# Sharing the left-over moves of the down groups, a later gelu, and a quarter of y on GpSimd

**Profiler page.** One profiled execution on the slowest core, in us unless ns is written; L12 is line 12 of the kernel. 1 busy time (PEld: TensorE's weight loads), 2 busy tenths in 40 slices (PEclk: granted clock), 3 DMA queues, 4 the chain that ended last, 5 costly groups with the idle time before them and its releaser, 6 DMA issues.

```text
span 2815.6 us, 45170 instructions
## 1 busy us (share of the span) xinstructions
PE 2783.5 (99%) x15887; PEld 2543.8 (90%) x15887; DVE 1783.7 (63%) x2583; ACT 1398.4 (50%) x2249; POOL 138.2 (5%) x136
## 2 busy tenths in 40 slices
PE   9999999999999999999999999999999999999997
PEld 8999999888888888888899999998888888888886
DVE  7666645676466755676866666447674567646665
ACT  5343334665445454545544443446655454545554
POOL 0000021000000000002200000220000000000013
PEclk9999999999999999999999999999999999999999
DMA  6444344454444444444444444444444444454442
GB/s 238 139 146 145 125 150 146 143 164 136 163 149 150 148 157 156 142 159 141 143 146 149 139 144 142 148 141 149 156 148 151 156 142 164 136 170 142 156 145 105
DMA packets 120782, 420.17 MB, mean 149 GB/s; under 512 B 13688, under 2 KB 19840, under 8 KB 120576
## 3 DMA queue, kind: packets, MB, share of 16 engines
q1 hardware_dynamic: 120128, 418.45, 45.3%
q10 hardware_dynamic: 576, 0.66, 0.1%
HBM read 412.92 MB, written 6.14 MB: 149 GB/s over the span
## 4 chain that ended last, share of the span: by engine, by line
PE 95%; ACT 2%; DVE 2%; issue 1%; DMA 0%; POOL 0%; ACTq 0%; DVEq 0%; POOLq 0%
PE gb L528 32%; PE gb L488 29%; PE gb L538 21%; PE ab L498 9%; PE ab L563 3%; ACT work L1021 2%; PE ab L576 1%; ACT w_hi L876 1%; DVE work L1242 0%; DVE x L1255 0%; DMA x<-in_x 0%; DVE x L1248 0%; PE ab L754 0%; DVE x L1257 0%; DVE work L1944 0%
## 5 line engine op out<-in xcount | busy, mean ns | idle before, releaser
L1218 DVE TENSOR_TENSOR w_lo<-raw,w_hi 128x1024 fp32r<-128x1024 f32 x767 | 945.8, 1244 | 710.6 <-ACT w_hi L876 707.4
L876 ACT ACTIVATE w_hi<-raw 128x1024 fp32r<-128x1024 f32 x769 | 811.5, 1058 | 1012.3 <-PE gb L488 452.1
L528 PE MATMUL gb<-a,w_hi 128*128 128x512 f32 x2816 | 684.5, 390 | 0.0
L488 PE MATMUL gb<-a,w_hi 128*128 128x320 f32 x2800 | 625.3, 312 | 2.1 <-DVE x L1257 1.5
L528 PEld LDWEIGHTS gb<-a,w_hi 128*128 128x128 f32 x2816 | 525.1, 188 | 106.3
L488 PEld LDWEIGHTS gb<-a,w_hi 128*128 128x128 f32 x2800 | 467.5, 188 | 5.0 <-issue 2.1
L488 PE MATMUL gb<-a,w_lo 128*128 128x320 f32 x1400 | 432.9, 309 | 0.0
L1021 ACT ACTIVATE work<-work 32x128 f32<-32x128 f32 x1088 | 335.2, 308 | 186.1 <-DVE work L1242 173.2
L538 PE MATMUL gb<-a,w_lo 128*128 128x320 f32 x2816 | 426.9, 309 | 0.0
L538 PEld LDWEIGHTS gb<-a,w_lo 128*128 128x128 f32 x2816 | 419.8, 188 | 6.9
L528 PE MATMUL gb<-b,w_hi 128*128 128x512 f32 x1408 | 344.1, 392 | 6.6 <-DVE x L1257 6.6
(11 more groups left out here) (199 smaller groups left out, 1664.2 us busy)
## 6 DMA issues: line engine op xcount, KB each, us to landing
raw<-in_weights SPq DMA_DIRECT2D x769, 512.0 KB, 3.4
out_y<-work SPq DMA_DIRECT2D x4, 640.0 KB, 3.0
out_c<-work SPq DMA_DIRECT2D x8, 257.0 KB, 4.8
x<-in_x SPq DMA_DIRECT2D x3, 640.0 KB, 7.2
work<-m_scratch SPq DMA_DIRECT2D x8, 192.0 KB, 4.8
work<-in_ret_tables SPq DMA_DIRECT2D x8, 160.0 KB, 3.2
work<-in_ml_state SPq DMA_DIRECT2D x8, 128.5 KB, 4.3
work<-in_w_pool SPq DMA_DIRECT2D x1, 1024.0 KB, 8.1
```

The costliest lines, as they stand in the source:

```text
L488: last = nc.tensor.matmul(bank(b, m), w[:, at:at + P], v, start=kg == k == n == 0, stop=kg == groups - 1 and k == UK - 1 and n == 2)
L528: last = nc.tensor.matmul(gb[:, 2 * p + m, :], w_hi[:, at:at + P], act[:, t:t + 512], start=q == k == 0, stop=final and low_first and k == ...
L876: nc.scalar.activation(w_hi[:, at:at + UW], raw[:, at:at + UW], ACT.Copy).then_inc(hi_ready, 1)
L1218: V.tensor_tensor(w_lo[:, at:at + UW], raw[:, at:at + UW], w_hi[:, at:at + UW].bitcast(F32), ALU.subtract).then_inc(lo_ready, 1)
```

**Starting point.**

| what | value |
|---|---|
| time, median of 3 runs | 2813.75 us (2811.75 to 2814.12) |
| the profiled execution's own time, and its span | 2817.45 us, 2815.6 us |
| TensorE (PE) busy | 2783.5 us, 99% |
| VectorE (DVE) busy | 1783.7 us, 63% |
| ScalarE (ACT) busy | 1398.4 us, 50% |
| GpSimd (POOL) busy | 138.2 us, 5% |
| ScalarE's small copies, L1021 | 1088 of 308 ns, 335.2 us |
| VectorE idle before L1248, ended by L1021 | 61.8 us, 24 times |
| ScalarE idle before gelu, L999, ended by the convolution | 83.1 us, 44 times |
| a VectorE multiply of 128 x 128 in the work buffer, L1557 | 284 ns |
| a GpSimd multiply of 128 x 320, L454 | 0.72 us, and 1.47 us while L1218 runs on VectorE |
| granted TensorE clock from 2731.20 to 2734.20 us, and from 2737 to 2753 us | 0.69, and 1.00 |
| eight matmuls of 512 columns (L528) at 2731.24 us, and at 2742.22 us | 2.89 us, and 2.00 us |
| VectorE's scaling of a quarter of y, L1944 | 1.45 us, four times |
| the four stores of y, L438 | 640 KB each, 3.0 us to landing |

**Task.**

```python
def conv_ffn(h, buf, w_up, w_gate, conv_w, conv_b, w_down):
    L = h.shape[1]
    up = h @ w_up
    gate = h @ w_gate
    ext = jnp.concatenate([buf.astype(gate.dtype), gate], 1)
    act = jax.nn.gelu(causal_dwconv(ext, conv_w, L) + conv_b)
    return (act * up) @ w_down, ext[:, -(FFN_CONV - 1):]
...
        x = x + y
    return (rms_norm(x, p['norm_final']), jnp.stack(o_S), jnp.stack(o_pool), jnp.stack(o_C),
...
```

**Modification.** In the down groups ScalarE makes the first eight of the sixteen copies, and VectorE makes the other eight right behind its transpose. In every group gelu stands behind the split of unit 2 on ScalarE instead of behind that of unit 1. At the end GpSimd scales the second quarter of y, and VectorE the other three; the stores wait accordingly.

```diff
@@ -322,7 +322,7 @@
             "ml_scores vm_turned ml_summed num_sq_ready ml_state ml_var ml_std ml_rs")
         h_ready, h_turned, o_tanh_ready, ml_y, ml_y_hi, ml_b_ready = sems(
             "h_ready h_turned o_tanh_ready ml_y ml_y_hi ml_b_ready")
-        y_ready, = sems("y_ready")
+        y_ready, y_ready_pool = sems("y_ready y_ready_pool")
         gate_scaled, left_summed, left_turned, left_placed, left_added = sems(
             "gate_scaled left_summed left_turned left_placed left_added")
 
@@ -434,7 +434,10 @@
             sp.wait_ge(f_ready, FT)
             sp.dma_start(ffn_out, ffn_rows[:]).then_inc(rows_stored, 16)
             for g in range(4):
-                sp.wait_ge(y_ready, g + 1)
+                if g == 1:
+                    sp.wait_ge(y_ready_pool, 1)
+                else:
+                    sp.wait_ge(y_ready, max(g, 1))
                 sp.dma_start(y_piece(y_out, g), y_piece(z, g)).then_inc(y_stored, 16)
             sp.wait_ge(ret_stored, 16 * HEADS)
             sp.wait_ge(c_stored, 16 * HEADS)
@@ -470,6 +473,11 @@
             squares(2, PR_ML - KT // 2)
             squares(3, PR_OUTC)
             squares(4, PR_END - KT // 2, KT // 2 - 1)
+            pool.wait_ge(z_ready, KT // UM)
+            pool.wait_ge(rt_half, 1)
+            y = y_piece(z, 1).rearrange("p (k t) -> p k t", k=KT // 2)
+            nc.gpsimd.tensor_tensor(y, y, rt[:, 0:HALF].unsqueeze(1).to_broadcast([P, KT // 2, HALF]), ALU.mult)\
+                .then_inc(y_ready_pool, 1)
 
 
         @block.tensor
@@ -1036,9 +1044,8 @@
                     with act.Fori(0, k // 2 - 1) as i:
                         for j in range(8):
                             split(Unit(u0 + AHEAD + 8 + j, i, 8))
-                            if j == 1:
+                            if j == 2:
                                 ffn_gelu(i + g)
-                            if j == 2:
                                 ffn_upper(i + g, i * 2)
                             if j in (4, 5):
                                 place_left(i + (group + 1), j - 4)
@@ -1047,19 +1054,18 @@
                     final = n == len(BLOCKS) - 1
                     for j in range(2 * quads):
                         split(Unit(down_u + AHEAD + j))
-                        if j == 1:
+                        if j == 2:
                             ffn_gelu(g + k // 2 - 1)
-                        if j == 2:
                             ffn_upper(g + k // 2 - 1, k - 2)
-                        if j in (quads, quads + 1):
-                            place_left(group, j - quads)
+                        if j == quads:
+                            place_left(group, 0)
                     if quads == 4:
                         assert not final
                         with act.Fori(0, 3) as i:
                             for j in range(8):
                                 split(Unit(down_u + AHEAD + 8 + j, i, 8))
-                                if j in (4, 5):
-                                    place_left(i + (group + 1), j - 4)
+                                if j == 4:
+                                    place_left(i + (group + 1), 0)
                     else:
                         for m in range(1, 4):
                             for j in range(2 * quads):
@@ -1071,8 +1077,8 @@
                                     else:
                                         act.wait_ge(pair_taken, down_p + done + 1)
                                         z_of(done)
-                                if j in (quads, quads + 1):
-                                    place_left(group + m, j - quads)
+                                if j == quads:
+                                    place_left(group + m, 0)
                     group += 4
                 if next_weight:
                     a_upper(KT // UM - 2, next_weight, pair_taken, down_p + KT // UM - 1)
@@ -1240,6 +1246,15 @@
                 dve.wait_ge(left_summed, group + 1)
                 dve.wait_ge(left_placed, group * 2)
                 V.transpose(left, ab[:, 1, :]).then_inc(left_turned, 1)
+
+            def place_rest(group):
+
+                dve.wait_ge(left_turned, group + 1)
+                for tokens in (2, 3):
+                    for feats in range(4):
+                        last = V.tensor_copy(left_t_blocks[feats * 32:(feats + 1) * 32, :, tokens, :],
+                                             left_blocks[tokens * 32:(tokens + 1) * 32, :, feats, :])
+                last.then_inc(left_placed, 1)
 
             def left_to_x(group, p):
 
@@ -1615,6 +1630,7 @@
                             ffn_lower(g + k // 2 - 1, k - 2)
                         if j == 2 * quads - 3:
                             turn_left(group)
+                            place_rest(group)
                         if j == 2 * quads - 1:
                             left_to_x(group, 0)
                         if j == 0:
@@ -1641,6 +1657,7 @@
                                     continue
                                 if j == 5:
                                     turn_left(i + (group + 1))
+                                    place_rest(i + (group + 1))
                                 if j != 6:
                                     split(Unit(down_u + AHEAD + 8 + j, i, 8))
                     else:
@@ -1648,6 +1665,7 @@
                             for j in range(2 * quads):
                                 if j == 2 * quads - 3:
                                     turn_left(group + m)
+                                    place_rest(group + m)
                                 if j == 0:
                                     add_wide_to_x(2 * m - 1, 1, down_u + 2 * quads * m, down_p + 2 * m)
                                     split(Unit(down_u + AHEAD + 2 * quads * m - 2))
@@ -1939,7 +1957,7 @@
                 at = slice(tokens * HALF, (tokens + 1) * HALF)
                 V.reciprocal(rt[:, at], std[:, at]).then_inc(rt_half, 1)
                 dve.wait_ge(rt_half, tokens + 1)
-                for half in range(2):
+                for half in range(tokens + 1):
                     y = y_piece(z, 2 * tokens + half).rearrange("p (k t) -> p k t", k=KT // 2)
                     V.tensor_tensor(y, y, rt[:, at].unsqueeze(1).to_broadcast([P, KT // 2, HALF]), ALU.mult)\
                         .then_inc(y_ready, 1)
```

**Forecast.** The prediction took TensorE, busy for 99% of the span, to bound the kernel. Its terms gave 2813.75 - 11.7 - 1.9 - 0.5 + 2.2 = 2801.9 us; it said 2802.5 us, from 2798 to 2808.

**After the run.**

| | before | after |
|---|---|---|
| time, median of 4 runs | 2813.88 us (2811.75 to 2814.12) | 2794.03 us (2793.24 to 2794.38) |

In the profiled execution after (2793.24 us, span 2791.4 us) TensorE is busy for 2769.2 us (99%), VectorE for 1824.7 us (65%) and ScalarE for 1344.4 us (48%); ScalarE's small copies are 896, 276.2 us.

A forecast was written before the change was run, and what follows sets the result against it.

The forecast's parts named there:

- The direction: Whole kernel: the change makes it faster, chance 0.86, against 0.11 for within 0.2% and 0.03 for slower.
- the largest term: Down groups of the 12-tile blocks and L488: TensorE's waits on x and the slow clock vanish, 11.7 us less.
- The later gelu costs 2.2 us: 12-tile blocks: gelu starts about 1.1 us later, so the last quarter of f does too; 2.2 us lost in two places.
- the prediction's strongest rival: All 44 groups: later gelu holds VectorE and TensorE 1.1 us each, 48 us lost against 14 won, 2848 us; slower: 0.03.
- the step from TensorE being busy for 99% of the span to its waits being all that can be won: Whole kernel: with TensorE busy for 99%, the change can only win back, or add to, the time in which TensorE waits.
- The stops on x and the slow clock, 11.7 us: Down groups of the 12-tile blocks and L488: 8.1 us of waits on x plus 3.6 us for the clock vanish.
- The end, 1.9 us: End of the kernel: half as many ScalarE moves shorten the 4.28 us wait of TensorE's last sum, saving 1.9 us.
- GpSimd's quarter of y wins 0.5 us: End of the kernel: GpSimd's quarter saves VectorE 1.45 us, but GpSimd's operations stretch beside VectorE; counted as 0.5 us won.

**Why the prediction was wrong.**

The change took off 19.85 us where 11.3 us were forecast. The direction and the largest term held; the step that failed is the one on gelu, whose sign was wrong.

**Main cause of the outcome: two separate waits of TensorE are gone.** One is for VectorE's additions to x in the down groups: with half of the left-over moves on VectorE and nothing else changed the kernel took 2799.85 us against 2814.59 for the kernel before, measured beside it, 14.74 us less. The other is for ScalarE's split (its rounding of one weight unit to the high part) in the gate and up groups: with the later gelu alone the kernel took 2808.14 us, 6.45 us less. Together that is 21.2 us, and the whole change shows 19.85.

**The later gelu costs 2.2 us: the step that failed.** It saves 6.45 us alone. The prediction had gelu start about 1.1 us later, by the split set ahead of it, and with it the last quarter of f, the hidden tiles that the down groups read, in the two 12-tile blocks. But before, ScalarE stood idle for 2.09 us ahead of that gelu, until VectorE's convolution was done, and the split fits into this time. In the trace after, the splits of units 1 and 2 run back to back from 2698.14 in 2.24 us, and gelu still waits 0.92 us and starts at 2701.30, when the convolution is ready; TensorE's wait for f is 0.7 us in all, in two places, before and after. What the old place cost was the reverse: gelu waited for the convolution and held up the split of unit 2, whose high part the next left-over product needs. Before, the weight loads of that product waited on ScalarE 38 times, 11.5 us; after, twice, 1.3 us, and each of the 36 loop turns whose wait went is some 0.16 us shorter. With gelu one split earlier than before, the waits were 46.6 us and the kernel 35.8 us slower. So a hold in every group, like the 48 us that the prediction's strongest rival laid to the later gelu by way of VectorE, does exist: by way of ScalarE's split, and at an earlier place.

**How it was missed.** The idle time ahead of gelu stood in the rows read for the prediction, and it took gelu's start as set by the splits all the same. For the waits it read the rows of the matmuls, where the left-over product has 0.4 us in all, in two waits; the others stand in the rows of the weight loads. Also, the step from TensorE being busy for 99% of the span to its waits being all that can be won took busy time for work: that time fell by 14.3 us (2783.5 to 2769.2) with the same 15,887 matmuls. The Trainium skill, in "Perfetto Trace Analysis" under "Identifying the Most-Contended Engine", says that matmul busy share is no good measure of how close a kernel is to its limit, and that the share of the peak rate and the busy share of the weight loads should be used. The traces agree on the matmuls' share, which is 99% before and after, with the span 24.2 us shorter; the busy time of the weight loads is 2543.8 us before and 2544.2 us after.

**The stops on x and the slow clock, 11.7 us: about right in the sum, with parts that missed.** In the 12-tile blocks 10.2 us of this were forecast (6.6 us of stops and 3.6 for the clock), and by the times between the transposes they give back 11.6. Each of the two long stops, with the slow clock behind it, was worth 4.2 us where 4.1 were forecast; each of the four short ones, 0.50 us in the matmuls' rows, was worth 0.79. The other 1.5 us stand where the mLSTM begins and not in these groups: 0.5 us of that stop is left, and the stage gives 0.4 us. The first down groups of the 16-tile blocks add 1.2 us that were not forecast; their waits too stood only in the weight loads (10.2 us in 10 waits on x, against 6.6 us in 6 for the matmuls). VectorE's eight copies take 1.85 us where at most 2.3 had been estimated, but the addition behind them is done 0.44 us before its bank is ready, not some 2 us: a split of VectorE's stands between. The part for the clock is less firm than it seemed: behind a stop of 2.29 us the granted clock fell to 0.61 and 0.69 in the trace before, but stayed at 1.00 once in the run with the later gelu alone, which made that stretch about 1.6 us shorter. What decides it was not tried.

**The end, 1.9 us: too small.** It is 3.0 us with VectorE scaling all of y. The wait for the last sum is 1.7 us shorter (4.28 to 2.56), about as forecast; 1.3 us more come from the sum itself, 3.17 to 1.88 us, with the granted clock at 1.00 where it was 0.57.

**GpSimd's quarter of y wins 0.5 us: not borne out.** Without it the kernel took 2794.19 us, with it 2794.03, which is the same within the runs' spread. In the traces the end, from the first reciprocal on, takes 12.0 us with it and 11.7 without. GpSimd's quarter takes 4.12 us, and the quarter that VectorE begins while it runs takes 2.99 us in place of 1.49: two quarters take 4.39 us where they took 2.89. The forecast had this stretching in it, but not that it would use up all of the 1.45 us. The Trainium skill, in "GPSIMD Engine Reference" under "Specifications", names GpSimd's SBUF interfaces as shared with VectorE, with contention for VectorE instructions that have two SBUF inputs. This multiply has two, and the traces agree by those numbers for the quarter begun behind GpSimd's; the one begun 0.12 us ahead of it took 1.49 us, as it does alone.

The sum, then: 2.2 us of loss that were in truth about 6 us of gain make some 8.2 us. That is about the distance from the sum of the terms, 2801.9 us, to the measured 2794.03. By the traces, whose gain is 21.8 us where the terms add up to 11.9, it is 8.2 of 9.9 us; the stops on x (13.2 us with the mLSTM's start, for 11.7) and the end (2.7 us, for 2.4) make the rest.

**What to carry to other kernels.**

On an engine that works in order, an instruction that waits for another engine holds up all that stands behind it: put it behind the independent work that TensorE needs soonest, as long as its own result is not late for that. To find such holds under a TensorE that looks busy, read the waits of its weight loads as well as those of its matmuls, and multiply short ones by their count. That product says where to look and not what it is worth: 36 waits of 0.28 us were worth 0.16 us each here. Where a transfer between layouts stands ahead of the release of a bank, split it over two engines so that both start at once.

**What the runs showed of the hardware.**

- In 36 loop turns a wait of 0.28 us in a weight load, which no matmul row shows as idle, cost 0.16 us; lengthened to 1.23 us, it cost some 0.95 us more. At four other places, the first down groups of the 16-tile blocks, weight loads waited 0.25 to 0.26 us, and without that the stretch was 0.25 to 0.29 us shorter.
- A copy of 32 x 128 float32 elements takes 220 ns on VectorE (eight in 1.85 us) and 308 ns on ScalarE (eight in 2.55 us).
- After stops of 2.29 to 2.31 us, TensorE's granted clock over 3 us was 0.61 and 0.69 in one execution, and 0.75 and 1.00 in another.
